# Reordering the attention pipeline, one tap of the last scan layer and two splits in a four-layer backbone

## The edit

Attention: within an iteration TensorE now does the scores of n, the first slot, the product of n-1, the second slot and the transposes of n; the three transposes of the next group move from slots 8 to 10 to slots 9 to 11; the context scores alternate between the two heads; modulation pieces change slots, and group 2 has four of them, group 3 four instead of five. ScalarE, VectorE and the prologue are reordered to match. In the last scan layer ScalarE's first tap of the second channel tile comes after `cb_dt(0)` and `cb_dt(1)`, as in layer 0. In pooling VectorE's splits of z move behind the steps of their tile, and the residual comes before a modulation column.

```diff
--- before.py
+++ after.py
@@ -33,7 +33,7 @@
     PGW = PW // 4
     WINDOWS = (2, 4, 8, 16)
     MOD_PIECES = 3 * D // 256
-    MODS_AT = (0, 2, 4, 7, MOD_PIECES)
+    MODS_AT = (0, 2, 4, 8, MOD_PIECES)
 
     ctx = ExitStack()
 
@@ -832,13 +832,10 @@
         if has_ssd:
             turned()
         first_tap(0)
-        if last_layer(L):
-            first_tap(1)
         if has_ssd:
             cb_dt(0)
             cb_dt(1)
-        if not last_layer(L):
-            first_tap(1)
+        first_tap(1)
         if i == 0:
             first_tap(2)
             ssd_act_cum(act, L)
@@ -1799,7 +1796,7 @@
                 (2, 4): ("out", 2, 0), (2, 5): ("out", 3, 0)}
 
     def mod_slot(g, slot):
-        if slot % (4 if g < 2 else 2) != 1:
+        if slot % (4 if g < 2 else 2) != (1 if g < 2 else 0):
             return None
         q = MODS_AT[g] + slot // (4 if g < 2 else 2)
         return q if slot >= 0 and q < MODS_AT[g + 1] else None
@@ -1817,9 +1814,8 @@
         def turn(g, r):
 
             if r == 0:
+                pe.wait_ge(s["norm_d"], norm_end(g + 1))
                 pe.wait_ge(s["kk_d"], 2)
-            elif r == 1:
-                pe.wait_ge(s["norm_d"], norm_end(g + 1))
             if 3 * g + r:
                 pe.wait_ge(s["turned_a"], 3 * g + r)
             for tt in range(NT):
@@ -1833,21 +1829,24 @@
             n = NPAIR * g + m
             if m == 0:
                 pe.wait_ge(s["turned_a"], 3 * g + 3)
-            if n == 0:
+            if n:
+                pe.wait_ge(s["exp_a"], 2 * n)
+            else:
                 pe.wait_ge(s["v_a"], 2)
             kT, qT = k_of(g), q_of(g)[p]
-            for e in range(2):
-                if n:
-                    pe.wait_ge(s["exp_a"], 2 * n - 1 + e)
-                hh = slice(64 * e, 64 * e + 64)
-                if j == 0:
-                    for tt in range(2):
+            if j == 0:
+                for tt in range(2):
+                    for e in range(2):
+                        hh = slice(64 * e, 64 * e + 64)
                         last = pe.matmul(bank[e][:, 256 * tt:256 * tt + 256], qT[hh, 128 * tt:128 * tt + 128],
                                          kT[hh, 0:SEG], start=True, stop=True)
-                else:
-                    last = pe.matmul(bank[e], qT[hh, 128 * (j + 1):128 * (j + 1) + 128], kT[hh, :],
-                                     start=True, stop=True)
-                last.then_inc(s["sc_p"], 1)
+                        if tt:
+                            last.then_inc(s["sc_p"], 1)
+            else:
+                for e in range(2):
+                    hh = slice(64 * e, 64 * e + 64)
+                    pe.matmul(bank[e], qT[hh, 128 * (j + 1):128 * (j + 1) + 128], kT[hh, :],
+                              start=True, stop=True).then_inc(s["sc_p"], 1)
 
         def turn_probs(n):
             if n == 0:
@@ -1895,10 +1894,10 @@
                     else:
                         pe.wait_ge(s["gs_d"], 2 * g + 1 + slot // 7)
                 gate_quarter(pe, L, g + 1, (6, 7), slot - 5)
-            if g < 3 and 8 <= slot < 11:
-                if slot == 8 and more:
+            if g < 3 and slot >= 9:
+                if slot == 9 and more:
                     pe.wait_ge(mod_done, mod_at(L + 1, MODS_AT[g + 1]))
-                turn(g + 1, slot - 8)
+                turn(g + 1, slot - 9)
             if g == 3:
                 if slot == 0:
                     pe.wait_ge(s["gs_d"], 8)
@@ -1914,7 +1913,7 @@
                 if mod_slot(g, slot) is not None:
                     pe.wait_ge(s["turned_a"], 3 * g + 3)
                     mod_sum(mod_slot(g, slot))
-                elif mod_slot(g, slot - 1) is not None:
+                elif g < 2 and mod_slot(g, slot - 1) is not None:
                     pe_mod_turn(pe, L + 1, mod_slot(g, slot - 1), 5, 256)
 
         for tt in range(2, NT):
@@ -1934,17 +1933,15 @@
         for g in range(NKV):
             for m in range(NPAIR):
                 n = NPAIR * g + m
-
                 scores(g, m)
-                if n >= 2:
-                    weigh(n - 2)
+                fill(g, 2 * m)
                 if n:
-                    turn_probs(n - 1)
-                fill(g, 2 * m)
+                    weigh(n - 1)
                 fill(g, 2 * m + 1)
+                turn_probs(n)
+                if more and g >= 2 and mod_slot(g, 2 * m) is not None:
+                    pe_mod_turn(pe, L + 1, mod_slot(g, 2 * m), 5, 256)
         N = NPAIR * NKV
-        weigh(N - 2)
-        turn_probs(N - 1)
         pe.wait_ge(s["exp_a"], 2 * N)
         stage_a(pe, L, 0)
         weigh(N - 1)
@@ -2029,29 +2026,29 @@
             for m in range(NPAIR):
                 n = NPAIR * g + m
                 exps(n)
+                if g == 3 and m < 2:
+                    act_gate(act, L, (2 * m, 2 * m + 1))
+                if more and mod_slot(g, 2 * m) is not None:
+                    act_mod_rows(act, L + 1, mod_slot(g, 2 * m), 5)
                 if g < 2 and m == 1:
                     read_half(g + 3, 0)
-                if n:
-                    probs_turned(n - 1)
+                if g < 3 and m == 5:
+                    turned(g + 1, 1)
+                    turned(g + 1, 2)
+                probs_turned(n)
                 if g < 2 and m == 1:
                     read_half(g + 3, 1)
-                if g == 3 and m < 2:
-                    act_gate(act, L, (2 * m, 2 * m + 1))
-                if g < 3 and m == 4:
-                    gate_tanh(g + 1, 0)
-                    gate_tanh(g + 1, 1)
-                    turned(g + 1, 0)
-                    turned(g + 1, 1)
-                if g < 3 and m == 5:
-                    turned(g + 1, 2)
                 if (g, m) in SPLIT_AT:
                     act_split(act, L, *SPLIT_AT[g, m])
                 if more and mod_slot(g, 2 * m + 1) is not None:
                     act_mod_rows(act, L + 1, mod_slot(g, 2 * m + 1), 5)
+                if g < 3 and m == 4:
+                    turned(g + 1, 0)
+                    gate_tanh(g + 1, 0)
+                    gate_tanh(g + 1, 1)
                 if g == 3 and m < 2:
                     for c in (2 * m, 2 * m + 1):
                         act_yhi(act, L, c)
-        probs_turned(NPAIR * NKV - 1)
         for c in range(4, chunks(L)):
             act_yhi(act, L, c)
         act_early(act, L, (0, 1))
@@ -2153,21 +2150,23 @@
             last.then_inc(s["kk_d"], 1)
         dve_split2(dve, L, "g", 0)
         dve_split2(dve, L, "q", 1)
+        dve_resid(dve, L - 1, (0, 1))
+        gate_product(0)
+        dve_resid(dve, L - 1, (2, 3))
         norm_sum(1)
-        dve_resid(dve, L - 1, (0,))
         norm_scale(1)
         norm_rotate(1, 2)
         norm_rotate(1, 3)
-        gate_product(0)
         dve_split2(dve, L, "q", 2)
         dve_split2(dve, L, "g", 1)
-        dve_resid(dve, L - 1, (1, 2, 3))
         for g in range(NKV):
             for m in range(NPAIR):
                 n = NPAIR * g + m
                 maxima(n)
                 if g < 3 and m == 5:
                     gate_product(g + 1)
+                if more and mod_slot(g, 2 * m - 1) is not None:
+                    dve_mod_col(dve, L + 1, mod_slot(g, 2 * m - 1), 5, 256)
                 if g < 3:
                     if m == 0:
                         norm_sum(g + 2)
@@ -2179,12 +2178,12 @@
                         norm_scale(g + 2)
                     elif m == 2:
                         norm_rotate(g + 2, 3)
-                if g and m == 1:
+                if n and m == 0:
                     gate_o(2 * g - 1)
-                if m == 4:
+                if m == 3:
                     gate_o(2 * g)
-                if more and mod_slot(g, 2 * m - 1) is not None:
-                    dve_mod_col(dve, L + 1, mod_slot(g, 2 * m - 1), 5, 256)
+                if more and mod_slot(g, 2 * m) is not None:
+                    dve_mod_col(dve, L + 1, mod_slot(g, 2 * m), 5, 256)
                 if (g, m) in SPLIT_AT:
                     dve_split(dve, L, *SPLIT_AT[g, m])
                 if g == 3 and m < 2:
@@ -2335,8 +2334,6 @@
             for t in range(4):
                 n = 4 * g + t
                 dve.wait_ge(s["up_a"], n + 1)
-                if t == 3:
-                    dve_split2(dve, L, "z", (g, 1))
                 src = up[:, t % 2, :, :]
                 for lv, m in enumerate(pool_steps(w)):
                     a, b = PADL - w // 2, PADL - w // 2 + SEG + w - m
@@ -2357,16 +2354,15 @@
                 T.wait(dve)
                 T.inc(dve.tensor_tensor(two(pf[:, :]), two(pf[:, :]), up[:, t % 2, :, PADL:PADL + SEG], ALU.subtract))
                 assert T.n == pool_tile_end(n)
-                if t == 1:
-                    dve_split2(dve, L, "z", (g, 0))
+                if t % 2:
+                    dve_split2(dve, L, "z", (g, t // 2))
                 dve.wait_ge(s["phi_a"], n + 1)
                 T.wait(dve)
```

(3 more changed lines are left out.)

## The program it belongs to

```python
def _attn_mixer(...):
    ...
    qx = _apply_rope(qx, cos, sin)
    kx = _apply_rope(kx, cos, sin)
    ...
    def attend(q, k, v):
        s = jnp.einsum('bqkgd,bskd->bkgqs', qg, k).astype(F32) * scale   # 16 heads, 4 kv heads, 64 wide
        p = jax.nn.softmax(s, axis=-1).astype(v.dtype)
        o = jnp.einsum('bkgqs,bskd->bqkgd', p, v)
        return o.reshape(bsz, nq, ATTN_WIDTH)
    out_x = (ox * jax.nn.silu(gx)) @ w_out
    out_c = (attend(qc, kc, vc) * jax.nn.silu(gc)) @ w_out if compute_ctx else None

def reference(...):
    for i in range(DEPTH):
        shift_x, scale_x, gate_x = jnp.split((sc @ mod_w[i] + mod_b[i])[:, None, :], 3, axis=-1)
        hx = x * (1.0 + scale_x) + shift_x
        ...
        x = _layer_norm(DEEPNORM_ALPHA * x + gate_x * out_x, ln_g[i], ln_b[i])
```

## Baseline

| what | value |
|---|---|
| median of three runs | 1576.49 us (1576.33 to 1579.76) |
| the profiled execution, its time / its span | 1576.49 us / 1575.2 us |
| TensorE matmul busy | 1470.3 us, 93% |
| VectorE busy | 1129.2 us, 72% |
| ScalarE busy | 710.6 us, 45% |
| GpSimd busy | 329.7 us, 21% |
| chain that ended last | PE 51%, DVE 32%, issue 8%, ACT 7% |

### Its profile

One profiled execution on the slowest core, in us unless ns is written; L12 is line 12 of the kernel. 1 busy time (PEld: TensorE's weight loads), 2 busy tenths in 40 slices (PEclk: granted clock), 3 DMA queues, 4 the chain that ended last, 5 costly groups with the idle time before them and its releaser, 6 DMA issues.

```text
span 1575.2 us, 22694 instructions
## 1 busy us (share of the span) xinstructions
PE 1470.3 (93%) x8557; PEld 1218.5 (77%) x8557; DVE 1129.2 (72%) x1680; ACT 710.6 (45%) x1271; POOL 329.7 (21%) x379
## 2 busy tenths in 40 slices
PE   5889999999998998997889999999998899999987
PEld 3768888888877898875658877877787788888875
DVE  0688999999984566766546645645436899999986
ACT  1554554454552253444544423223424556565552
POOL 1043344434441010001000000000000144434340
PEclk9999999999999999998989999999999999999988
DMA  9245644556443313223232255354241343433433
GB/s 322 72 135 161 170 124 135 161 161 187 140 128 107 121 44 97 91 80 125 83 116 94 73 169 186 94 176 143 85 141 40 88 133 108 130 112 109 130 118 126
DMA packets 169420, 197.38 MB, mean 125 GB/s; under 512 B 9696, under 2 KB 151648, under 8 KB 169312
## 3 DMA queue, kind: packets, MB, share of 16 engines
q1 hardware_dynamic: 158480, 163.08, 32.9%
q0 software_dynamic: 9296, 30.19, 7.3%
q10 hardware_dynamic: 1536, 2.67, 0.5%
HBM read 194.59 MB, written 1.31 MB: 124 GB/s over the span
## 4 chain that ended last, share of the span: by engine, by line
PE 51%; DVE 32%; issue 8%; ACT 7%; POOL 1%; DMA 1%; SPq 0%; DVEq 0%; ACTq 0%; POOLq 0%
PE ps L415 13%; PE ps L417 12%; PE ps L416 12%; DVE xc L901 7%; DVE w_lo L384 5%; DVE cum_b L909 3%; PE ps L444 2%; ACT w_hi L377 2%; ACT Wb L766 2%; PE ps L1876 2%; PE ps L596 1%; PE ps L1860 1%; DVE Wb L928 1%; DVE Hs L946 1%; PE ps L602 1%
## 5 line engine op out<-in xcount | busy, mean ns | idle before, releaser
L415 PE MATMUL ps<-h_hi,w_hi 128*128 128x512 f32 (+2 forms) x1088 | 413.0, 380 | 9.8 <-issue 4.9
L417 PE MATMUL ps<-h_hi,w_lo 128*128 128x512 f32 (+2 forms) x1088 | 399.5, 367 | 0.0
L416 PE MATMUL ps<-h_lo,w_hi 128*128 128x512 f32 (+2 forms) x1088 | 399.3, 367 | 0.0
L384 DVE TENSOR_TENSOR w_lo<-raw,w_hi 128x1024 fp32r<-128x1024 f32 (+1 forms) x205 | 246.1, 1234 | 132.1 <-ACT w_hi L377 130.5
L377 ACT ACTIVATE w_hi<-raw 128x1024 fp32r<-128x1024 f32 (+1 forms) x205 | 208.7, 1050 | 133.2 <-PE ps L417 114.6
L415 PEld LDWEIGHTS ps<-h_hi,w_hi 128*128 128x128 f32 (+1 forms) x1088 | 206.5, 190 | 55.1 <-issue 20.9
L417 PEld LDWEIGHTS ps<-h_hi,w_lo 128*128 128x128 f32 (+1 forms) x1088 | 206.1, 189 | 34.2
L416 PEld LDWEIGHTS ps<-h_lo,w_hi 128*128 128x128 f32 (+1 forms) x1088 | 206.7, 190 | 31.0
L901 DVE SCALAR_TENSOR_TENSOR xc<-ps,gp,xc 128x508 f32<-128x508 f32 (+1 forms) x224 | 162.6, 728 | 19.4 <-ACT xc L735 13.5
L417 PE MATMUL ps<-w_hi,ylo 128*128 128x512 f32 x384 | 150.6, 392 | 0.0
L1105 POOL DMA_DIRECT2D cum_b<-cum_scratch x96 | 71.8, 754 | 250.1 <-PE ps L596 169.4
(11 more groups left out here) (258 smaller groups left out, 2592.3 us busy)
## 6 DMA issues: line engine op xcount, KB each, us to landing
raw<-in_mod_w SPq DMA_DIRECT2D x80, 512.0 KB, 4.6
raw<-in_ssm_w_in SPq DMA_DIRECT2D x64, 512.0 KB, 4.8
cum_b<-cum_scratch POOLq DMA_DIRECT2D x96, 256.0 KB, 5.7
raw<-in_ssm_w_in SPq DMA_DIRECT2D x66, 256.0 KB, 4.2
raw<-in_ssm_w_out SPq DMA_DIRECT2D x32, 512.0 KB, 4.9
raw<-in_pool_w_in SPq DMA_DIRECT2D x32, 512.0 KB, 4.9
raw<-in_attn_w_in SPq DMA_DIRECT2D x20, 512.0 KB, 3.9
raw<-in_pool_w_out SPq DMA_DIRECT2D x16, 512.0 KB, 4.2
```

The lines of the kernel that those rows point to most:

```text
L384: dve.tensor_tensor(lo[:, 0:width], raw[:, r % RS, 0:width], hi[:, 0:width].bitcast(F32), ALU.subtract).then_inc(lo_done, 1)
L415: pe.matmul(o, hi_s, hi_m, start=first, stop=False)
L416: pe.matmul(o, hi_s, lo_m, start=False, stop=False)
L417: return pe.matmul(o, lo_s, hi_m, start=False, stop=last)
```

## Forecast, written ahead of the run

The prediction took TensorE's path to count in attention and pooling, and VectorE to bound the last layer. Its terms summed as 1576.5 - 12 + 19 = 1583.5 us; it predicted 1583 us, range 1566 to 1596.

## On the chip

Run time went up by 1.5%.

| | before | changed |
|---|---|---|
| median | 1577.92 us (1576.33 to 1579.76) | 1601.42 us (1596.30 to 1606.97) |
| ratio, 95% interval | 1 | 1.0146 (1.0120 to 1.0173) |
| span of the profiled execution | 1575.2 us | 1597.6 us |
| TensorE / VectorE busy | 1470.3 / 1129.2 us | 1481.6 / 1126.8 us |

The kernel became slower by 1.46%, about 23 us. Instructions that both traces have cut the span into parts; each part is the time from the start of one to the start of the next.

A forecast was written before the change was run, and what follows sets the result against it.

The forecast's parts named there:

- pooling was booked at nothing: Pooling layer: TensorE ran nearly full there, so no change in time was booked.
- the tap of the last layer: Last scan layer: VectorE stands 2.7 us in each of seven steps for ScalarE's first tap, 19 us more.
- nothing would absorb the waits: Last scan layer: with VectorE 96% busy, its waits lengthen the time in full, 19 us.
- The strongest way to the other side: Last layer, attention: TensorE hides most of 2.7 us, attention returns 24 us; about 1562 us; faster by over 0.3%: 0.24.
- 12 us less: Attention: net saving on TensorE's path, about 17 us saved and about 5 us given back.
- some 17 us of waits and slow clock saved: Attention: TensorE's waits at the next group's transposes and the modulation pieces shrink, about 17 us with slow clock.
- 5 us given back: Attention: the softmax chain must end inside one iteration, with little other work late in group 3; about 5 us lost.
- a wait of 8.8 us to the transposes of the next group: Attention: TensorE stands 8.8 us in three waits for the next group's one-bank transposes.
- The sum: Whole kernel: 12 us less in attention, nothing in pooling, 19 us more in the last layer, to 1583.5 us.

## Afterwards

### Why the prediction was wrong

**The main cause.** The changed kernel is 23 us slower because of two moves outside attention, and each is shown by putting it back. With VectorE's split of the second half of z back ahead of the fourth tile's steps in pooling, the kernel took 1586.91 us in place of 1601.42; with ScalarE's first tap back ahead of the Wb products in the last layer, 1589.44 us; with both, 1572.00 us, a ratio of 0.9975 (0.9962 to 0.9988) to the kernel before. By the ratios (1.0146 less 1.0058, and 1.0146 less 1.0078, times 1577 us) that is some 14 and 11 us, and 27 us together. Taken from the kernel with both undone, the same two moves cost 17 us (1589.44 less 1572.00) and 15 us (1586.91 less 1572.00), so either price is known to a few us only.

**The step that failed: pooling was booked at nothing.** The prediction gave the pooling layer no term at all, for the reason that TensorE ran nearly full there. That layer grew by 13.4 us. A full engine doesn't mean that nothing can stop it; it means that every stop costs. What it had to ask was what the moved split sets free. The split is the last reader of two of the four raw buffers, and the loads that follow in the ring, the next modulation weights, wait for it. In the third of pooling's four groups, the timeline's rows of VectorE's split and of TensorE's modulation pieces, first before, then changed (start, duration, and in brackets the idle time ahead; a piece reads two buffers, and a row of x8 is the products from one):

```profile
1019.95 2.35 DVE L384 TENSOR_TENSOR w_lo<-raw,w_hi 128x1024 fp32r<-128x1024 f32 x2
...
1028.22 1.07 PE L444 MATMUL ps<-raw,c_col 128*32 128x256 f32 x16
```

```profile
1023.58 2.35 DVE L384 TENSOR_TENSOR w_lo<-raw,w_hi 128x1024 fp32r<-128x1024 f32 x2
...
1028.74 0.64 PE L444 MATMUL ps<-raw,c_col 128*32 128x256 f32 x8 [0.33 <-DMA raw<-in_mod_w]
1031.71 0.64 PE L444 MATMUL ps<-raw,c_col 128*32 128x256 f32 x8 [2.33 <-DMA raw<-in_mod_w]
```

The split starts 3.6 us later (1023.58 for 1019.95), and the weights of the pieces that had started at 1028.22 aren't there: TensorE stands 0.33 and 2.33 us. The chain of waits of the changed kernel has the load that it follows there:

```profile
1025.96 5.70 DMA raw<-in_mod_w
```

With 5.70 us from the freed buffer to the landed weights, some 3.6 us of delay became 2.66 us of waits: some 1 us had been to spare. The delay grows with the window of the group, for there are more steps ahead of the split (by VectorE's timeline they take 2.1, 2.8, 3.5 and 4.3 us). TensorE's waits follow it in part: 1.45, 1.31, 2.66 and 4.44 us, 9.9 in all. The growth of that part of the trace was 13.4 us. The rest fits the clock, which was granted at 0.96 to 0.98 in four stretches of 40 us where it had been 1.00, so about 5 us of slow clock, an estimate (40 times 0.04 + 0.04 + 0.03 + 0.02), less a wait of 1.7 us for modulation rows that only the kernel before shows; that share was read from the traces and not tested by itself. The kernel before with this split alone moved took 1589.56 us, ratio 1.0074 (1.0057 to 1.0091), with 9.8 us of the same wait: the changed attention isn't needed for it.

**Right in mechanism, too large in size: the tap of the last layer.** The prediction said that VectorE, 96% busy there, would stand 2.7 us in each of seven steps, 19 us in all. The trace shows these waits (most were 2.5 us), 17.9 us more than before, and behind them TensorE's waits for VectorE's scan state Hs grew from 1.9 to 11.1 us. But the layer grew by 13.4 us, and putting the tap back alone gave some 11 us. That nothing would absorb the waits was the part that was off: VectorE's waits for the high parts of weights fell from 14.8 to 11.3 us, since a later VectorE finds ScalarE's results ready. With the tap back they were 14.7 us again. Nor was VectorE 96% busy throughout: over the whole layer it had been 91% (316.3 of 345.7 us). The strongest way to the other side had TensorE hide most of the 2.7 us, and attention give back all of its 24 us of waits and slow clock; 13.4 of the 17.9 us came through, and attention's iterations gave 5.0 us.

**Right in sign, too large in size: attention.** The forecast was 12 us less, from some 17 us of waits and slow clock saved and 5 us given back. (It put a wait of 8.8 us to the transposes of the next group; that row is the wait of the first scores behind them for ScalarE's copy of the last one, and the transposes had 2.5 us of their own.) With the two moves above undone the kernel is faster by about 4 us. In the iterations TensorE's wait at the modulation pieces went from 10.3 us, each time until VectorE had copied a modulation column (one copy from 743.49 to 743.64 us, the pieces behind it at 743.74), to none, and that for their weights from 0.7 to 2.0 us. The three one-bank transposes of the next group's k and q, with those scores, cost 7.6 us for 11.3 (spread over two iterations they still wait for ScalarE's copies, up to 2.1 us each). The new wait for the division, now inside one iteration, was 8.3 us where 5 had been booked; it comes in the first iterations of groups 2 and 3 (counted from 0) too (3.5 and 1.8 us), and not only at the end of group 3. All waits of the iterations fell from 24.1 to 17.9 us, and the part came out 5.0 us shorter; the prologue became 2.1 us longer, which the prediction had not booked. There TensorE stood 4.1 us before its first transposes for a normalisation that now comes after the residual, where its longest wait had been 3.2 us (6.2 us in all for 4.6). With both moves undone and VectorE's old order there as well the kernel took 1572.81 us for 1572.00 us, so the price of this wait isn't shown by the medians.

That longer wait came with a lower clock. The three rows are of the changed kernel: the stretch from 587 to 641 us (busy time of PE, PEld, DVE, ACT and POOL, granted clock, share of DMA, GB/s), and from TensorE's timeline four transposes behind the long wait and four behind a short one.

```profile
587.00:641.00 54.00, 47.85 (x320) 43.52 (x322) 36.93 (x60) 17.93 (x31) 6.07 (x3) 0.87 0.26 78
```

```profile
625.46 1.09 PE L1824 MATMUL ps<-ident,kk 128*128 128x128 f32 x4 [4.09 <-issue]
```

```profile
729.70 0.66 PE L1824 MATMUL ps<-ident,qn 128*128 128x128 f32 x4 [1.06 <-ACT ys L1985]
```

Four transposes took 1.09 us behind a wait of 4.09 us and 0.66 us behind one of 1.06 us, with a granted clock of 0.50 from 625.4 to 627 us, the lower of its two levels (1.2 GHz), and of 1.00 (2.4 GHz) from 729.6 to 731 us. Over the stretch it was 0.87, where it was 0.93 from 589 to 641 us before. The Trainium skill, TensorE: Matmul & The Clock Gate, Part 1, calls the lower level the default, which activity releases; by that rule the trace agrees, the transposes behind the longer stop being the slow ones.

**The sum.** Predicted: -12 + 0 + 19 = +7. The traces show -2.9 (attention with its prologue), +13.4 (pooling), +13.4 (last layer), -1.6 before all of it: +22.3 of the 22.4 us between the spans. The direction was right; 9 us of gain too much and 6 us of cost too much nearly offset each other, and 13 us were not looked for.

### What to carry to other kernels

When an operation is moved on an engine that isn't the bound, ask which buffer it frees and which load waits for that buffer: here 3.6 us of delay on VectorE, with a load of 5.7 us behind it, became 2.7 us of standing in one of pooling's groups, on a TensorE that was busy for 39.6 of 40 us there before. Where one engine serves two consumers, the short operation that the bound engine needs first goes first: ScalarE's tap of 0.78 us cost VectorE 0.6 us in the whole layer ahead of 2.46 us of other products, and some 2.5 us a step behind them. The largest block of a diff need not decide it: attention's saving of some 4 us drowned in two moves of a few lines.

### What was not expected of the hardware

Waits are not interchangeable: 17.9 us of new waits on a VectorE that had been busy for 91% of its layer lengthened the layer by 13.4 us, and another of its waits shrank by 3.5 us. And short stops can come with a lower clock too: 9.9 us of waits in pooling, none over 2.5 us, stood beside a granted clock of 0.96 to 0.98 in four stretches of 40 us, and the stage grew by 13.4 us. In the last of its four groups two stops of 2.48 and 1.96 us lay 0.64 us of work apart, and eight small products took 0.64 us between them and 1.08 us behind them; from 1098 to 1101 us the granted clock was 0.50, the lower of its two levels.
